# Attention loop of a two-layer hybrid block: three units deep instead of two, and another place for the gate modulation tiles

### Which function is being tuned?

```python
mod = (silu_c @ w_ada[i] + b_ada[i]).reshape(c.shape[0], 6, 1, D_MODEL)
...
s_loc = jnp.where(valid, jnp.einsum('bqhgd,bkhd->bhgqk', qb, kb).astype(F32), -jnp.inf)
s_ctx = jnp.einsum('bqhgd,bkhd->bhgqk', qb, k_ctx).astype(F32)
...
p = jax.nn.softmax(jnp.concatenate([s_loc, s_ctx, s_snk], axis=-1), axis=-1).astype(v.dtype)
return (jnp.einsum('bhgqk,bkhd->bqhgd', p[..., :band], vb)
        + jnp.einsum('bhgqk,bkhd->bqhgd', p[..., band:-1], v_ctx))
...
x = x + mod[:, 2] * mix_x
x = x + mod[:, 5] * channel_mixer(...)
```

### What does the change do?

The loop has one step more. At step i TensorE now issues the transposes of unit i-2, then the scores of unit i, then the product with V of unit i-3; ScalarE copies the transposed block of unit i-2 before the exponential of unit i. The norm of a finished block comes one step later on VectorE, ScalarE and GpSimd. The four gate tiles move from steps 3, 6, 9 and 12 to steps 12, 20, 25 and 29 (their sums one step behind each). The Hyena and scan pieces keep their steps; no buffer is added.

```diff
--- before.py
+++ after.py
@@ -483,7 +483,7 @@
 
             return ap.unsqueeze(1).broadcast_to([ap.shape[0], n] + list(ap.shape[1:]))
 
-        ADA_EVERY = 3
+        ADA_AT = [12, 20, 25, 29]
         HY_FWD = [[(8, 10), (16, 18)], [(7, 8), (12, 13)]]
         HY_SPEC = [[(9, 11), (17, 19)], [(8, 9), (13, 14)]]
         HY_INV = [[(13, 14), (21, 22)], [(10, 11), (15, 16)]]
@@ -491,7 +491,7 @@
 
         def att_norm_at(layer, b):
 
-            return min(8 * b + 10, 8 * len(blocks_out(layer)))
+            return min(8 * b + 11, 8 * len(blocks_out(layer)) + 1)
 
         gsel = con("gsel").rearrange("p (s d) -> p s d", s=2)
 
@@ -768,12 +768,22 @@
                 V.drained()
                 us = units(layer)
                 turned = {}
-                for i in range(len(us) + 2):
+                for i in range(len(us) + 3):
                     for n, t in enumerate(GATE_TILES if layer == 0 else []):
-                        if i == ADA_EVERY * (n + 1):
+                        if i == ADA_AT[n]:
                             ada_products(0, t)
-                        if i == ADA_EVERY * (n + 1) + 1:
+                        if i == ADA_AT[n] + 1:
                             ada_sums()
+                    if 2 <= i <= len(us) + 1:
+                        b, h = us[i - 2]
+                        lo, hi = keys_of(b)
+                        c.hear(p_ready)
+                        o = S.open()
+                        for x in range((hi - lo) // P):
+                            last = nc.tensor.transpose(o[:, x * P:x * P + P], pr[:, (i - 2) % 2, x * P:x * P + P],
+                                                       ident)
+                        S.close(last)
+                        turned[i - 2] = S.n
                     if i < len(us):
                         b, h = us[i]
                         g, j = h // GROUP, h % GROUP
@@ -781,26 +791,16 @@
                         o = V.open()
                         V.close(mm(o[:, 0:hi - lo], qt[64 * g:64 * g + 64, j, b * P:b * P + P],
                                    kt[64 * g:64 * g + 64, lo:hi]))
-                    if 1 <= i <= len(us):
-                        b, h = us[i - 1]
-                        lo, hi = keys_of(b)
-                        c.hear(p_ready)
-                        o = S.open()
-                        for x in range((hi - lo) // P):
-                            last = nc.tensor.transpose(o[:, x * P:x * P + P], pr[:, (i - 1) % 2, x * P:x * P + P],
-                                                       ident)
-                        S.close(last)
-                        turned[i - 1] = S.n
-                    if i >= 2:
-                        b, h = us[i - 2]
+                    if i >= 3:
+                        b, h = us[i - 3]
                         lo, hi = keys_of(b)
                         g, n = h // GROUP, (hi - lo) // P
-                        pe.wait_ge(a_free, turned[i - 2])
+                        pe.wait_ge(a_free, turned[i - 3])
                         if h == 0 and b >= 2:
                             c.hear(o_free)
                         for x in range(n):
                             kb = lo // P + x
-                            last = mm(O_BANKS[b % 2][:, h * HD:h * HD + HD], pt[:, (i - 2) % 2, x * P:x * P + P],
+                            last = mm(O_BANKS[b % 2][:, h * HD:h * HD + HD], pt[:, (i - 3) % 2, x * P:x * P + P],
                                       tokp[:, kb, COL_V + g * HD:COL_V + g * HD + HD], x == 0, x == n - 1)
                         if h == HEADS - 1:
                             last.then_inc(o_full, 1)
@@ -1392,7 +1392,7 @@
                     rsqrt(qrst[:, b, h0:10], qsum[:, b, h0:10], h40[:, b, h0:10])
                 rsqrt(srst[:, 0:nb], ssum[:, 0:nb], mhalf[:, 0:nb])
                 h16 = mhalf[:, 0:16].rearrange("p (b h) -> p b h", b=NB)
-                for i in range(8 * nb + 2):
+                for i in range(8 * nb + 3):
                     for b in range(nb):
                         if i == att_norm_at(layer, b):
                             rsqrt(srst[:, b:b + 1], ssum[:, b:b + 1], mhalf[:, 0:1])
@@ -1554,20 +1554,20 @@
 
             def attention(layer):
                 us = units(layer)
-                for i in range(len(us) + 2):
+                for i in range(len(us) + 3):
                     for n, t in enumerate(GATE_TILES if layer == 0 else []):
-                        if i == ADA_EVERY * (n + 1):
+                        if i == ADA_AT[n]:
                             take_ada(4)
+                    if 2 <= i <= len(us) + 1:
+                        b, h = us[i - 2]
+                        lo, hi = keys_of(b)
+                        take_copy(pt[:, (i - 2) % 2, 0:hi - lo], lambda o: o[:, 0:hi - lo])
                     if i < len(us):
                         b, h = us[i]
                         lo, hi = keys_of(b)
                         c.hear(sc_ready)
                         c.tell(f(pr[:, i % 2, 0:hi - lo], sc[:, i % 2, 0:hi - lo], ACT.Exp,
                                  bias=negm[:, b % 2, h:h + 1], accum_out=psumr[:, b % 2, h:h + 1]), p_ready)
-                    if 1 <= i <= len(us):
-                        b, h = us[i - 1]
-                        lo, hi = keys_of(b)
-                        take_copy(pt[:, (i - 1) % 2, 0:hi - lo], lambda o: o[:, 0:hi - lo])
                     for b in blocks_out(layer):
                         if i == att_norm_at(layer, b):
                             c.hear(act_asked)
@@ -2073,7 +2073,7 @@
                     hyena(layer, i)
                     if layer == 1:
                         scan(i)
-                if HY_NORM[layer][1] == len(us) + 1:
+                if HY_NORM[layer][1] == len(us) + 2:
                     hy_scale(layer, 1)
                 dve.sem_inc(y_ready, nb)
 
```

### What does the profiler show before the change?

The page is one execution under the profiler, slowest core; times in us unless marked ns, Lnnn a source line. Parts: engine busy times, 40 slices in busy tenths (PEclk is TensorE's granted clock), DMA queues, the critical chain, the costliest instruction groups (busy, mean ns, idle before and its releaser), DMA issues.

```text
span 1949.3 us, 20714 instructions
## 1 busy us (share of the span) xinstructions
PE 1803.6 (93%) x8590; PEld 875.1 (45%) x8590; DVE 549.3 (28%) x1356; ACT 282.6 (14%) x651; POOL 32.4 (2%) x44
## 2 busy tenths in 40 slices
PE   5998899798999999999999977899799979997997
PEld 2454555444444454444556655343334333442442
DVE  3207456533322343210142854201010110101012
ACT  2211143212000001000122321001101010110010
POOL 0001000000000000000010000000000000000000
PEclk8999889699999999999999987999899989998999
DMA  9223242044666497462212016999999999999994
GB/s 354 77 76 118 73 149 82 1 145 145 222 200 208 152 319 241 160 213 80 87 33 76 1 43 245 374 341 371 389 391 372 375 392 389 362 390 393 381 378 185
DMA packets 227100, 437.63 MB, mean 225 GB/s; under 512 B 9640, under 2 KB 79656, under 8 KB 226856
## 3 DMA queue, kind: packets, MB, share of 16 engines
q1 hardware_dynamic: 226984, 435.99, 62.2%
HBM read 434.92 MB, written 1.05 MB: 224 GB/s over the span
## 4 chain that ended last, share of the span: by engine, by line
PE 86%; DVE 6%; issue 3%; DMA 2%; ACT 1%; POOL 0%; SPq 0%; POOLq 0%; DVEq 0%
PE bank L999 16%; PE bank L1098 16%; PE bank L528 11%; PE bank L1055 8%; PE bank L1111 8%; PE bank L1006 4%; PE bank L625 3%; PE bank L1062 2%; PE bank L643 2%; PE bank L1091 1%; PE bank L782 1%; DVE mem L1715 1%; PE bank L979 1%; PE bank L564 1%; DVE Y L1715 1%
## 5 line engine op out<-in xcount | busy, mean ns | idle before, releaser
L999 PE MATMUL bank<-mem,X 128*64 128x512 f32 (+1 forms) x1536 | 324.8, 571 | 45.5 <-issue 45.5
L1098 PE MATMUL bank<-mem 128*128 128x512 f32 (+1 forms) x768 | 312.3, 560 | 1.5 <-ACT mem L1411 1.5
L528 PE MATMUL bank<-mem 128*128 128x512 f32 (+1 forms) x544 | 222.4, 567 | 2.9 <-ACT mem L1411 2.9
L1411 ACT ACTIVATE mem<-bank 128x256 f32<-128x256 f32 (+3 forms) x260 | 114.4, 454 | 712.5 <-PE bank L1098 318.2
L999 PEld LDWEIGHTS bank<-mem,X 128*64 128x64 f32 x1536 | 107.6, 139 | 225.7 <-issue 218.2
L1098 PEld LDWEIGHTS bank<-mem 128*128 128x128 f32 x768 | 143.7, 191 | 145.2 <-issue 140.1
L1715 DVE TENSOR_TENSOR GATE<-GATE,bank 128x256 f32<-128x256 f32 (+1 forms) x72 | 23.8, 359 | 531.3 <-ACT GATE L1411 531.3
L1111 PE MATMUL bank<-mem 128*128 128x512 f32 x352 | 158.9, 592 | 0.0
L528 PEld LDWEIGHTS bank<-mem 128*128 128x128 f32 x544 | 105.2, 196 | 109.7 <-issue 103.7
L1055 PE MATMUL bank<-mem,GATE 128*64 128x512 f32 x640 | 144.5, 593 | 0.0
L1411 ACT ACTIVATE GATE<-bank 128x256 f32<-128x256 f32 (+2 forms) x120 | 41.2, 371 | 573.5 <-PE bank L999 412.4
(11 more groups left out here) (227 smaller groups left out, 1411.1 us busy)
## 6 DMA issues: line engine op xcount, KB each, us to landing
mem<-in_moe_w_gate SPq DMA_DIRECT2D x80, 1024.0 KB, 11.5
mem<-in_moe_w_up SPq DMA_DIRECT2D x80, 1024.0 KB, 13.8
mem<-in_moe_w_down SPq DMA_DIRECT2D x40, 2048.0 KB, 14.5
mem<-in_w_ada SPq DMA_DIRECT2D x24, 1024.0 KB, 5.3
mem<-in_w_ada SPq DMA_DIRECT2D x10, 2048.0 KB, 8.1
mem<-in_ffn_w_gate SPq DMA_DIRECT2D x20, 1024.0 KB, 5.5
mem<-in_ffn_w_up SPq DMA_DIRECT2D x20, 1024.0 KB, 8.1
mem<-in_ffn_w_down SPq DMA_DIRECT2D x20, 1024.0 KB, 10.0
```

Source lines behind the costliest of these rows:

```text
L528: last = mm(o, lhsT(k), rhs(k), start=(k == 0), stop=(k == KD - 1))
L999: last = mm(o[64 * h:64 * h + 64, 0:n], xe[:, k, 0:64], gu[:, k, :, n // 2 * h:n // 2 * h + n // 2], start=k == 0, stop=k == KD - 1)
L1098: last = mm(bank[4 + b][:, 0:2 * u], ht[:, k, (b0 + b) * P:(b0 + b) * P + P], gu[:, k, :, 0:u], k == 0, k == KD - 1)
L1411: return nc.scalar.activation(o, i, func, **kw)
```

### How long did it take before?

| what | value |
|---|---|
| time, median of three | 1954.48 us (1954.3 to 1960.55) |
| profiled execution | 1951.11 us, span 1949.3 us |
| TensorE / VectorE / ScalarE busy | 1803.6 / 549.3 / 282.6 us |
| TensorE on the chain that ended last | 86% |
| attention of layer 0: first scores to first output transposes | 248.6 to 389.85 us |
| attention of layer 1: last product with V, first output transposes | 1142.36, 1153.20 us |
| granted clock (1.00 is full), 270 to 340 us, each stretch of 10 us | 1.00 |
| 340:350, 350:360, 360:370, 370:380, 380:390 us | 0.50, 0.99, 0.52, 0.50, 0.50 |
| VectorE busy in the stretches of 10 us from 290 to 350 us | 7.30, 9.29, 4.38, 2.97, 8.64, 5.65 us |
| the same from 350 to 390 us | 5.43, 7.13, 5.55, 4.13 us |

### Did it help?

About level: a run takes 0.37% more time than it did.

Over twenty runs each, the changed kernel took 1967.26 us (median; 1958.32 to 1970.58) and the kernel before 1957.81 us (1952.06 to 1964.19). The ratio is 1.0037, with a 95% interval of 1.0023 to 1.0051: slower.

A forecast was written before the change was run, and what follows sets the result against it. TensorE at full clock was taken to bound layer 0's attention to about 320 us, then late VectorE, with TensorE waiting at half clock. Layer 0 -9.4 - 3.5 + 1.4 + 3.5 = -8 us, layer 1 -2.5 us: 1944 us, range 1936 to 1951.

The forecast's parts named there:

- The step that failed: Layer 0's attention up to about 320 us: TensorE works without gaps at full clock, so three tiles out save 10.9 us.
- the premise that TensorE, if it stays busy, runs at full clock: Layer 0, steps 20 and 21: inverse transform at full clock, two matmuls taking 1.06 us instead of 2.02.
- The forecast for the first 16 steps: Layer 0's first stretch: three gate tiles leave, 10.9 us, less 1.5 us for VectorE around steps 9 to 11: -9.4 us.
- The rival: Layer 0, steps 20 to 31: clock stays at half, moved tiles cost 7 us each, about 1961 us; slower had chance 0.05.
- The tiles of steps 20 and 25 in idle time: Layer 0: step 20's tile fills gaps, inverse transform runs faster, -3.5 us; step 25's additions lengthen VectorE's work, +1.4 us.
- that of step 29: Layer 0, step 29: tile without a gap costs 5 us, less 1.5 us for the deeper loop's shorter waits: +3.5 us.
- The deeper loop: Layer 0's attention: one more unit of depth shortens waits, taken as 1.5 us off the cost of step 29's tile.
- Layer 1, -2.5 us: Layer 1's attention: VectorE's last block norm, one step later, no longer waits 2.1 us for the product with V; -2.5 us.

### Why was the prediction wrong?

The prediction was 1944 us, 0.5% to 0.7% faster than before, with a chance of 0.05 for slower; measured was 0.37% slower (ratio 1.0037, 1.0023 to 1.0051).

**The main cause.** Moving the gate tile away from step 3 of layer 0's attention left TensorE at half clock for 36 us longer. Attention runs at half clock at first in both kernels (0.50 from 250 to 260 us). Before, the 16 matmuls of the tile's product came at 260 us, and the clock rose inside them (2.43 us, against 1.92 at full and 3.64 at half), so that the next scores were at full clock at 262.7 us; in the changed kernel that was at 298.7 us. In the changed kernel only scores over 64 rows, 128-column transposes and 64-column products with V ran until the forward transform at 292 us; TensorE was busy without a gap from 255 us on and the clock stayed at 0.50. The same steps took 37.1 us there and 19.9 us in the changed kernel with two constant matmuls of 128 rows and 512 columns put in at step 3: 17.2 us lost (steps 3 to 8, from one trace of each). That kernel took 1950.92 us, 0.36% faster than before (0.9964, 0.9949 to 0.9979); with the first tile alone put back at step 3 it was 1952.31 us (0.9979). With the new steps for the tiles and the old loop it was 1968.35 us (1.0050), so the deeper loop was not what held the clock down. Six matmuls of 64 columns, or two over 64 rows, put in at the same place left the clock at half, at ratios of 1.0051 and 1.0063.

**The step that failed.** The prediction took it that up to about 320 us TensorE works without gaps at full clock, and so that the three tiles taken out were worth their own time, 10.9 us. The stretch of 250 to 260 us, at 0.50, was not looked at, nor what ended it: that was the first of the tiles taken away. With it failed the premise that TensorE, if it stays busy, runs at full clock; from 255.3 to 292.0 us it was busy all the time, at 0.50. The forecast for the first 16 steps was -9.4 us; measured was +7.0 us (81.6 against 74.6). With the clock back the forecast is about right: -7.5 us with the two matmuls added (67.1 against 74.6), which themselves took 3.2 us (258.57 to 261.73).

**The rival was the wrong one.** The prediction's way to a slower kernel put half clock in steps 20 to 31, where the trace of before has it, and gave about 1961 us. The half clock that cost the time was in steps 2 to 8.

**The tiles of steps 20 and 25 in idle time, -3.5 and +1.4 us; that of step 29, +3.5 us; +1.4 us in sum.** Measured in the changed kernel from step 16 to the output transposes: +3.8 us (70.4 against 66.6); with the two long matmuls added -0.1 us (66.5). The idle time was used as forecast: the waits of 1.68 and 3.12 us for ScalarE were gone. But others came for VectorE, 2.02 and 0.44 us behind the tile of step 20, 1.83 and 1.61 us behind that of step 25 (where 1.4 was taken), and the inverse transform still ran its first matmuls at a reduced clock (1.72 us, before 2.02), so the 3.5 us for it did not come. The tile of step 29 cost 3.64 and 3.16 us, 6.8 in all, where 5 was taken.

**The deeper loop.** It was taken to save some 1.5 us at the end and to make the waits short. Alone it gave nothing: ratio 1.0016 (1.0001 to 1.0032), layer 0's attention 142.8 us against 141.2. Two of the waits for the exponential, 1.68 and 3.12 us, were replaced by waits for the Hyena's products on VectorE, of 1.47 and 4.10 us, and for a bank; a later one stayed (3.94 us, before 3.01).

**Layer 1, -2.5 us.** The wait of 2.1 us for the last product with V was indeed gone, but from the first scores to the output transposes the changed kernel took 93.7 us and the one before 90.5. This is no loss that can be put on the change: with the new tile steps and the old loop, where layer 1's program is that of before, the profiled execution took 95.1 us. The scatter there is as large as the effect. The end of the stretch is steady, though: from the last scores to the output transposes the two traces with the old loop have 18.07 and 18.06 us, the six with the new one 17.51 to 17.53. So the new loop with its later norm was worth 0.5 us there, where 2.5 was taken; what it did ahead of that stays open.

**What the traces overstate.** The two profiled executions differ by 18.5 us, the medians by 9.5. Of the 18.5 us, 10.8 lie in layer 0's attention (152.0 against 141.2), 1.5 ahead of it, 3.0 between it and layer 1's attention and 3.2 in that; behind it there is no difference (796.1 us to the end of the span in both). The profiled execution of before was 6.7 us under its median. What layer 0's attention lost is of the size of what the medians lost. Where the clock rose in the four shortest executions of the changed kernel (1958.3 to 1959.0 us) no trace shows.

### What carries over to other kernels?

Before a long matmul is moved or taken away, read the granted clock on both sides of it and ask which work raised it: here a product of 1.9 us was worth 17 us, because nothing else in the next 30 us did that. In this kernel the work that ran on at full clock did not bring the clock up from half, so TensorE's busy time did not tell. Where a stage begins at half clock, try a piece of work that has to be done anyway at its start, one in whose form the traces show the clock rising (here matmuls over 128 rows and 512 columns), and only the surplus in the idle time of later steps: with one tile back at step 3 and three later, this kernel was 0.2% faster than before.

### What did the runs show of the hardware?

- TensorE without gaps is not enough for full clock. Busy 10.00 of 10 us with the same kinds of matmuls, the stretch from 270 to 280 us ran at a granted clock of 0.50 (1.2 GHz) in the changed kernel and 1.00 (2.4 GHz) in the one with two long matmuls ahead of it. Both levels lasted through the same kinds of work, for 31 us at half (261.1 to 292.0 us) and 16 us at full (262.3 to 278.7 us). The Trainium skill, "TensorE: Matmul & The Clock Gate", section "What's actually happening", says that "the default state is throttled, and activity releases the throttle"; the rises in these traces agree with it, but the 36.7 us of gapless busy time at 0.50 (255.3 to 292.0 us in the changed kernel) show that what the profile counts as busy did not always release it.
- In these runs the clock rose inside a gate product (128 rows, 512 columns: 2.43, 3.35 and 3.24 us), inside two added matmuls of 128 rows (3.32 us) and, where none of these stood at step 3, inside a forward transform (6.27, 5.67, 5.02 and 6.02 us). It did not rise in four pieces of 64 rows and 512 columns (3.78 us) or in twelve of 128 rows and 64 columns (2.66 us). The rise does not always come inside the product: that of step 29 took 3.64 us, all at half clock, in all six kernels that have it there. In the changed kernel the clock rose in the sums of the next step (3.16 us, 1.94 at full); in the other five these sums were at full clock already (1.94 us).
- The Trainium skill, "TensorE: Matmul & The Clock Gate", section "Part 4: PE-mode transpose", says that transposes do not count as busy for the clock in the way that other matmuls do. Transposes were part of the mix that stayed at half clock here; no run takes them by themselves, so it neither bears this out nor speaks against it.
- From one execution to the next the time of a stage with short matmuls moves by microseconds with the clock: layer 1's attention, the same program, took 90.5 us at a mean granted clock of 0.90 in the kernel before and 95.1 us at 0.83 in the one with the new steps for the tiles alone.
